# Hybrid decoder step: contiguous weights, late sums in the convolution, spread expert loads, fifteen copied experts

## The chip, the cores and the metric

The kernel runs on all eight cores of one Trainium2 chip. Each core takes one row of the prompt batch (2048 tokens) and 16 sample sequences of 4 tokens, 17 tiles of up to 128 tokens in all; the cores don't exchange data. The metric is the device time of the slowest core, in microseconds (us).

## The reference

For each token row x with a condition row c:

```
mod = silu(c) @ w_ada + b_ada                       # six rows of 1024: sh1, sc1, gt1, sh2, sc2, gt2
n = rms_norm(x, g_mix) * (1 + sc1) + sh1
u, a, g = split(n @ w_in)                           # 512 channels each
ys = S5 recurrence of u (32 groups, 64 complex states), gelu, GLU with w_glu
v = a * sigmoid(g); yc = silu(layer_norm(depthwise_conv31(v) + b_dw))
x = x + gt1 * ([rms_norm(ys) | rms_norm(yc)] @ w_out)
n2 = rms_norm(x) * (1 + sc2) + sh2
x = x + gt2 * sum over 2 of 32 experts: weight * (silu(n2 @ w1) * (n2 @ w3)) @ w2
y = rms_norm(x, g_fin)
```

The states of the recurrence and the last 30 rows of v (`cc_p`, `cc_s`) are outputs too. Each token picks one of four groups of experts and two experts in it.

## The kernel before

The program is a chain of stages. Between two of them `end_stage` puts two barriers of all engines (L1636, L1638), so a stage begins when the last engine of the one before is done. All weights lie in HBM as float32; POOL's DMA queue (q0) casts to bf16 on the way, SP's (q1) copies without a cast.

**Input** (`inp_*`, L148 to L398). POOL loads `w_ada` in pieces of 512 columns into two buffers `wa`: first the four pieces of the scale and shift rows (`ROWS`), the third and fourth only when PE has used a buffer; `w_in` stands between and behind them, then eight more pieces for the other four rows, which go to a scratch tensor. PE makes each row piece with 8 matmuls for the prompt row (`cP`, 128 equal columns) and 8 for the sample rows (`cS`) at L363; DVE adds the bias, which a broadcast DMA has put on 128 partitions (`badaP`, likewise `gmix`), at L303 and finishes the scale at L306. The norms of the first four token tiles (L269, L273) wait for all of this; then come transposes (L345) and x @ `w_in` in blocks `BLKS` of 512, 512, 512, 512 and 64 tokens (L377 on). At the end SP stores `cc_s` and waits for it (L175, L176).

**Convolution** (`conv_*`, L419 to L523). A block has four channel tiles m. For each, PE sums 31 products with diagonal matrices over shifted inputs (taps, L504; the matrices are built by ACT and DVE at the start, L464). ACT evicts with the bias (`xc`, L443), POOL squares (L424), PE sums over channels with a matrix of ones (L510 the values, L516 the squares), DVE and ACT make mean and deviation and normalize, ACT applies silu (L452), POOL squares again (L428), PE sums again (L522, for the rms norm), DVE scales and writes `mergedT`. Each of `xc` and `xq` exists once, and PE's order is taps, the three sums, taps of the next block. Ahead of its squares POOL issues 14 copies `wb_scr<-w` (`cast_halves`, L412), each half of one expert's weights, from float32 to bf16, DRAM to DRAM.

**SSM** (L527 to L964). POOL works out the angles of the recurrence (`ssm_angles_pool`, L551 to L555) in several rounds; behind the second stand ten more copies, later the load of `w_out` (L596).

**Output** (L967 to L1146). Per tile: x1 = x + gate * (merged @ `w_out`) (PE L1126, DVE L1062, L1065), the norm (L1080, L1082), its transposes (L1135) and the router's logits. SP loads `xtD` and stores `x_scr` (L980) and `n_scr`; the buffers turn over every three tiles. POOL issues the loads of the first two experts, `load_w` (L999, 2 MB in bf16) and `load_w2` (L1005, 1 MB), as soon as the modulation rows are in.

**Routing**, then **MoE** (`moe_*`). 48 tiles of up to 256 tokens, in 16 groups of three: two tiles of this group's own experts and one that serves as a further tile of any expert that needs it. PE does L1497 (transposes), L1517 (w1, w3), L1537 (w2). Own weights are loaded by POOL from `w` or, where `copied(j)` holds (j >= 12 and j % 3 == 1), by SP from `wb_scr` (L1371, L1373); the third tile's are always gathered by index as float32 into `s_wf` (L1339) and cast by ACT (L1426) and DVE (L1462). POOL's queue also carries the gathers of token rows (L1155) and the scatter of results (L1346). A last stage combines the results (L1595 on).

## Time and profile before

| | us |
|---|---|
| three runs, median (lowest to highest) | 1754.2 (1753.0 to 1758.6) |
| profiled execution, and its span on core 7, the slowest | 1763.84, 1762.3 |
| spans of cores 0 to 7 | 1717.9, 1743.8, 1712.9, 1738.1, 1716.9, 1738.0, 1740.2, 1762.3 |

| stage, core 7 | ends at | length |
|---|---|---|
| input | 214.7 | 214.7 |
| convolution | 439.3 | 224.6 |
| SSM | 730.0 | 290.7 |
| output | 887.6 | 157.6 |
| routing | 959.6 | 72.0 |
| MoE | 1645.1 | 685.5 |
| last | 1761.7 | 116.6 |

In the convolution the taps of blocks 1 to 4 begin at 268.31, 318.74, 367.92 and 418.05 us. The profile is one execution, taken on the slowest core; its engines are PE (matmul), DVE, ACT, POOL and SP, with a trailing q for an engine's own sequencer. "PEclk" or clock is the granted share of the full TensorE clock. A DMA share is the time that packets took on the core's 16 DMA engines, as a share of all of them. A timeline row holds start, duration, engine, line, operation, out<-in and, in brackets, the idle time before and what ended it.

### The profile page before, as it was taken

The numbers are of one execution on the slowest core, as the hardware profiler recorded it, in microseconds if no ns is written. First come the engines' busy times: TensorE is split into PE (matmuls) and PEld (weight loads), VectorE is DVE, ScalarE is ACT, GpSimd is POOL, SyncE is SP. The second block draws the span as 40 slices with busy tenths as digits, with TensorE's granted clock in tenths as the row PEclk, the third lists the DMA queues.
The fourth block names the chain that finished last, engine by engine and source line by source line (L and its number), as shares of the span: only waits on it lengthen the run. The fifth ranks groups of instructions, "written<-read, shape, count | busy, mean of one in ns | idle before, by whom it ended". The sixth has DMA issues, their size and how long they took to land. (4 is left out here: it accounts for less than half of the span.)

```text
span 1762.3 us, 23555 instructions; the slowest of 8 cores (1712.9 to 1762.3 us)
## 1 busy us (share of the span) xinstructions
...
## 2 busy tenths in 40 slices
...
GB/s 203 130 156 99 84 108 108 110 114 52 102 108 108 96 56 1 104 199 241 162 71 122 250 205 180 178 179 170 177 183 222 243 233 202 192 204 79 181 330 254
DMA packets 76871, 272.85 MB, mean 155 GB/s; under 512 B 26522, under 2 KB 41114, under 8 KB 64756
## 3 DMA queue, kind: packets, MB, share of 16 engines
...
q8 instruction: 70, 1.15, 0.3%
...
## 5 line engine op out<-in xcount | busy, mean ns | idle before, releaser
L1517 PE MATMUL p_gup<-s_xT,s_wsl 128*128 128x256 bf16 x3072 | 350.8, 276 | 2.5 <-DVE s_xT L1488 2.5
L1517 PEld LDWEIGHTS p_gup<-s_xT,s_wsl 128*128 128x128 bf16 x3072 | 304.5, 99 | 54.4 <-issue 8.2
L1537 PE MATMUL p_dnp<-s_wsl,s_hid 128*128 128x512 bf16 x768 | 203.0, 406 | 88.1 <-ACT s_yo L1444 87.5
L1537 PEld LDWEIGHTS p_dnp<-s_wsl,s_hid 128*128 128x128 bf16 x768 | 70.8, 102 | 195.9 <-issue 144.2
L1468 DVE TENSOR_TENSOR s_hid<-p_gup,s_sgs 128x512 bf16<-128x512 f32 x96 | 64.9, 689 | 199.8 <-ACT s_sgs L1431 199.8
L1346 POOL DMA_INDIRECT ys_scr<-s_yo,s_yrow_i x96 | 112.0, 1166 | 119.9 <-DVE s_yo L1481 98.6
L1462 DVE CAST s_wsl<-s_wf 128x3584 bf16<-128x3584 f32 x32 | 64.8, 2025 | 150.2 <-DMA s_wf<-w,s_wrow_i 150.2
L1426 ACT CAST s_wsl<-s_wf 128x2560 bf16<-128x2560 f32 x32 | 74.5, 2327 | 172.8 <-DMA s_wf<-w,s_wrow_i 167.8
L504 PE MATMUL p_cps<-s_gluB,s_diag 128*128 128x512 bf16 x496 | 109.4, 382 | 14.7 <-DVE s_diag L464 14.7
L1155 POOL DMA_INDIRECT s_w_out_b<-n_scr,s_xrow_i x96 | 99.5, 1036 | 66.8 <-PE p_tpx L1497 36.0
L1431 ACT ACTIVATE s_sgs<-p_gup 128x512 f32<-128x512 f32 x96 | 55.7, 595 | 186.8 <-PE p_gup L1517 186.8
L1481 DVE COPY s_yo<-p_dnp 128x512 f32<-128x512 f32 x96 | 66.2, 690 | 99.5 <-PE p_dnp L1537 99.5
L1595 PE MATMUL p_mixG<-s_gG,s_dgG 128*128 128x512 f32 (+1 forms) x136 | 73.2, 693 | 46.1 <-DMA s_gG<-ys_scr 46.1
L1339 POOL DMA_INDIRECT s_wf<-w,s_wrow_i x32 | 33.1, 1035 | 202.4 <-ACT s_wsl L1426 149.6
L504 PEld LDWEIGHTS p_cps<-s_gluB,s_diag 128*128 128x128 bf16 x496 | 48.5, 98 | 75.7 <-issue 18.4
L1444 ACT COPY s_yo<-p_dnp 128x512 f32<-128x512 f32 x96 | 56.6, 590 | 79.8 <-PE p_dnp L1537 79.8
L1126 PE MATMUL p_moD<-s_w_out_b,s_mergedT 128*128 128x512 bf16 (+1 forms) x272 | 68.1, 409 | 6.1 <-PEq L1638 4.3
L999 POOL DMA_DIRECT2D s_wsl<-w x20 | 11.5, 576 | 216.6 <-SPq L1636 138.9
L1595 PEld LDWEIGHTS p_mixG<-s_gG,s_dgG 128*128 128x128 f32 (+1 forms) x136 | 28.6, 219 | 90.4 <-issue 90.4
L1451 ACT COPY s_xT<-p_tpx 128x1024 bf16<-128x1024 bf16 x48 | 48.5, 1009 | 56.5 <-PE p_tpx L1497 56.5
L1497 PE MATMUL p_tpx<-s_identb,s_w_out_b 128*128 128x128 bf16 x768 | 51.5, 221 | 13.9 <-PEq L1638 13.9
L522 PE MATMUL p_stp<-s_xq,s_ones 128*128 128x512 f32 (+1 forms) x40 | 25.2, 800 | 47.4 <-POOL s_xq L428 47.4
...
## 6 DMA issues: line engine op xcount, KB each, us to landing
...
```

Of the source, the lines that this page charges most:

```text
L504: ins = pe.matmul(out, t.diag[:, m, k, :], rhs, start=(k == 0), stop=(k == CW - 1))
L1126: ins = pe.matmul(t.mo[(i % 2) * 2 + h][0:R, :], merged_tile(c, k, i), c.w_out_b[:, k, h * 512:(h + 1) * 512], start=(k == 0), stop=(k == 7))
L1155: pool.indirect_dma_start(out=m.xe[j % 3][:, s, :], out_offset=None, in_=d.n2_scr[:, :], in_offset=bass.IndirectOffsetOnAxis(ap=m.xrow_i[: ...
L1346: pool.indirect_dma_start(out=d.ys_scr[:, :], out_offset=bass.IndirectOffsetOnAxis(ap=m.yrow_i[:, 2 * j + s:2 * j + s + 1], axis=0), in_=t ...
L1426: act.copy(m.wsl[(3 * o + 2) % NB][:, h * HROW + w.start:h * HROW + w.stop], m.wf[:, w]).then_inc(t.wf_act, 1)
L1444: act.copy(t.yo[j % 3][:, s, 0:512], t.dnp[0][:]).then_inc(t.yo_lo, 1)
L1462: dve.tensor_copy(m.wsl[(3 * o + 2) % NB][:, h * HROW + w.start:h * HROW + w.stop], m.wf[:, w]).then_inc(t.wf_dve, 1)
L1468: dve.tensor_tensor(t.hid[j % 2][:, 2 * q:2 * q + 2, :], t.gup[:, 2 * q:2 * q + 2, 256:512], t.sgs[:, 2 * q:2 * q + 2, :], ALU.mult).then_ ...
L1481: dve.tensor_copy(t.yo[j % 3][:, s, 512:1024], t.dnp[1][:]).then_inc(t.yo_hi, 1)
L1517: ins = pe.matmul(t.gup[:, n, x * 256:(x + 1) * 256], w[:, x * 4096 + k * DE + n * 128:x * 4096 + k * DE + (n + 1) * 128], t.xT[j % 2][:, ...
L1537: ins = pe.matmul(t.dnp[h][:], t.hid[j % 2][:, k, s * 128:(s + 1) * 128], w[:, W13 + k * D + h * 512:W13 + k * D + (h + 1) * 512], start=( ...
L1595: ins = pe.matmul(t.mix[i % 2][0:R, h, :], t.dg[i % 3][0:R, k, 0:R], t.g[i % 6][0:R, k, h * 512:(h + 1) * 512], start=(k == 0), stop=(k == 1))
```

## The change

- Layouts on the host: `w_ada`, `w_in`, `w_out` and `w_glu` are stored so that what a partition receives is contiguous in HBM.
- The four row pieces have four buffers `wrow` (the two `wa` and the two `nT`) and are issued at once. `b_ada` and `g_mix` come as single rows; PE adds the bias as a ninth product with K = 1 in float32 and spreads `g_mix` by two such products, which DVE copies. `cst`, `sgn`, `vec4`, `wdw` and the index tables are loaded later, behind the norms of later tiles. `w_in` is split into `w_u` and `w_ag`.
- SP's wait for `cc_p` and `cc_s` stands in the convolution stage.
- Convolution: three PSUM banks for the taps, `xc` and `xq` doubled, both squares by ACT (the first from PSUM), and PE's order is taps m = 0 of a block, the sums of the block before, taps m = 1 to 3, the rms sums of the block before. POOL has only the copies, 13 halves.
- `NCOPY` goes from 12 to 15: `copied(j)` holds from j = 4 on. The SSM stage has 17 halves.
- In the output stage each of the four expert loads waits for a tile: 3, 6, 9 and 12.

```diff
@@ inp_sp
+    sp.dma_start(out=t.grow[:], in_=d.I["g_mix"]).then_inc(t.vec_ld, 16)
+    sp.dma_start(out=t.brow[:], in_=d.I["b_ada"][0:1, 0:2 * D]).then_inc(t.vec_ld, 16)
...
-        if i == 0:
-            sp.dma_start(out=t.badaP[:, D:2 * D], in_=d.I["b_ada"][0:1, D:2 * D].to_broadcast([128, D])).then_inc(t.vec_ld, 16)
-            sp.dma_start(out=t.gmix[:], in_=d.I["g_mix"].to_broadcast([128, D])).then_inc(t.vec_ld, 16)
-        if i == 1:
-            sp.dma_start(out=t.badaP[:, 0:D], in_=d.I["b_ada"][0:1, 0:D].to_broadcast([128, D])).then_inc(t.vec_ld, 16)
         if i == NX - 1:
             sp.dma_start(out=t.bada[:], in_=d.I["b_ada"][0:1, 2 * D:6 * D].to_broadcast([17, 4 * D])).then_inc(t.bada_ld, 16)
+        if i == NX + 1:
             sp.dma_start(out=t.cst[:], in_=d.I["cachef"]).then_inc(t.cst_ld, 16)
+        if i == NX + 5:
...
-    sp.wait_ge(t.cc_st, 32)
...
+def load_ada(pool, d, to, n, sem):
+    pool.dma_start(out=to[:], in_=d.I["w_ada"][n * 128:(n + 1) * 128, :].rearrange("p (k n) -> p k n", k=8)).then_inc(sem, 16)
...
@@ inp_pool
     for n in range(4):
-        if n == 2:
-            pool.dma_start(out=t.w_in_b[:, :, 0:512], in_=d.I["w_in"][:, 0:512].rearrange("(k p) n -> p k n", p=128)).then_inc(t.win_ld[0], 16)
-        if n >= 2:
-            pool.wait_ge(t.row_ready, 2 * (n - 1))
-        pool.dma_start(out=t.wa[n % 2][:], in_=d.I["w_ada"][:, ROWS[n] * 512:(ROWS[n] + 1) * 512].rearrange("(k p) n -> p k n", p=128)).then_inc(t.wa_ld[n % 2], 16)
-    pool.dma_start(out=t.w_in_b[:, :, 512:1536], in_=d.I["w_in"][:, 512:1536].rearrange("(k p) n -> p k n", p=128)).then_inc(t.win_ld[1], 16)
+        load_ada(pool, d, t.wrow[n], ROWS[n], t.wrow_ld[n])
+    pool.dma_start(out=t.w_u[:], in_=d.I["w_in"][:, 0:4096].rearrange("p (k n) -> p k n", k=8)).then_inc(t.win_ld[0], 16)
+    pool.wait_ge(t.row_ready, 2)
+    pool.dma_start(out=t.w_ag[:], in_=d.I["w_in"][:, 4096:].rearrange("p (k n) -> p k n", k=8)).then_inc(t.win_ld[1], 16)
     pool.memset(c.gluB[:, :, 0:CB], 0.0)
     for j in range(8):
         if j >= 2:
             pool.wait_ge(t.mp_ready, j - 1)
         else:
-            pool.wait_ge(t.row_ready, 2 * (j + 3))
+            pool.wait_ge(t.row_ready, 2 * (j + 1))
+            pool.wait_ge(t.tp_ready, 1)
...
@@ inp_dve, inp_pe
-    dve.wait_ge(t.vec_ld, 48)
+    for h in range(2):
+        dve.wait_ge(t.g_ready, h + 1)
+        dve.tensor_copy(t.gmix[:, h * 512:(h + 1) * 512], t.pp[2 + h][:]).then_inc(t.gmix_ready, 1)
+    dve.wait_ge(t.gmix_ready, 2)
     for n in range(4):
-        js, hs = slice(ROWS[n] * 512, (ROWS[n] + 1) * 512), slice(n % 2 * 512, (n % 2 + 1) * 512)
+        hs = slice(n % 2 * 512, (n % 2 + 1) * 512)
         for pi, R in ((0, 128), (1, 64)):
-            to = (t.sc if n < 2 else t.sh)[pi][0:R, hs]
+            row = t.pp[(2 * n + pi) % 4][0:R, :]
             dve.wait_ge(t.row_ready, 2 * n + pi + 1)
-            dve.tensor_tensor(to, t.pp[(2 * n + pi) % 4][0:R, :], t.badaP[0:R, js], ALU.add).then_inc(t.rows_used if n < 2 else t.shift_ready, 1)
             if n < 2:
-                dve.wait_ge(t.rows_used, 2 * n + pi + 1)
-                dve.scalar_tensor_tensor(to, to, 1.0, t.gmix[0:R, hs], ALU.add, ALU.mult).then_inc(t.scale_ready, 1)
+                dve.scalar_tensor_tensor(t.sc[pi][0:R, hs], row, 1.0, t.gmix[0:R, hs], ALU.add, ALU.mult).then_inc(t.rows_used, 1)
+            else:
+                dve.tensor_copy(t.sh[pi][0:R, hs], row).then_inc(t.rows_used, 1)
...
+    pe.wait_ge(t.ones_ready, 1)
+    pe.wait_ge(t.vec_ld, 32)
+    for h in range(2):
+        pe.matmul(t.pp[2 + h][:], c.ones32[0:1, :], t.grow[:, h * 512:(h + 1) * 512], start=True, stop=True).then_inc(t.g_ready, 1)
     pe.wait_ge(t.identb_ready, 1)
     pe.wait_ge(t.cT_done, 3)
     for n in range(4):
-        pe.wait_ge(t.wa_ld[n % 2], 16 * (n // 2 + 1))
+        pe.wait_ge(t.wrow_ld[n], 16)
         for pi, (cc, R) in enumerate(((t.cP, 128), (t.cS, 64))):
+            if n == 1:
+                pe.wait_ge(t.gmix_ready, pi + 1)
             if n >= 2:
                 pe.wait_ge(t.rows_used, 2 * (n - 2) + pi + 1)
+            row = t.pp[(2 * n + pi) % 4][0:R, :]
             for k in range(8):
-                ins = pe.matmul(t.pp[(2 * n + pi) % 4][0:R, :], cc[:, k, :], t.wa[n % 2][:, k, :], start=(k == 0), stop=(k == 7))
-            ins.then_inc(t.row_ready, 1)
+                pe.matmul(row, cc[:, k, :], t.wrow[n][:, k, :], start=(k == 0), stop=False)
+            pe.matmul(row, c.ones32[0:1, 0:R], t.brow[:, ROWS[n] * 512:(ROWS[n] + 1) * 512], start=False, stop=True).then_inc(t.row_ready, 1)
...
@@ copied, cast_halves
-NCOPY = 12
+NCOPY = 15
-    return j >= 12 and j % 3 == 1
+    return j >= 3 and j % 3 == 1
-        e = 2 * (h // 2 + 4) + 1
+        e = 2 * (h // 2 + 1) + 1
-            r = (j // 3 - 4) * 128
+            r = (j // 3 - 1) * 128
...
@@ conv_pool, conv_act
-    cast_halves(pool, d, c, 0, 14)
...
+    cast_halves(pool, d, c, 0, 13)
+def conv_evac_act(act, c, t, bi, m):
+
+    n, w = 4 * bi + m, slice(0, BLKS[bi][1])
+    act.wait_ge(t.cps_ready, n + 1)
+    if bi >= 2:
+        act.wait_ge(t.merged, 4 * (bi - 2) + m + 1)
+        act.wait_ge(t.rms_ready, bi - 1)
+    bias = c.vec4[:, V_BDW, m:m + 1]
+    act.activation(t.xc[bi % 2][m][:, w], t.cps[n % NCPS][:, w], AF.Identity, bias=bias).then_inc(t.xc_ready, 1)
+    act.activation(t.xq[bi % 2][m][:, w], t.cps[n % NCPS][:, w], AF.Square, bias=bias).then_inc(t.xq_ready, 1)
...
+    for bi in range(5):
+        conv_evac_act(act, c, t, bi, 0)
+        if bi >= 1:
+            conv_mean_act(act, c, t, bi - 1)
+        conv_evac_act(act, c, t, bi, 1)
+        if bi >= 1:
+            conv_silu_act(act, c, t, bi - 1)
+        conv_evac_act(act, c, t, bi, 2)
+        conv_evac_act(act, c, t, bi, 3)
+        if bi >= 1:
+            conv_sd2_act(act, c, t, bi - 1)
...
@@ conv_pe
+def conv_sums_pe(pe, c, t, bi):
+
+    w = slice(0, BLKS[bi][1])
+    pe.wait_ge(t.xc_ready, 4 * bi + 4)
+    if bi >= 1:
+        pe.wait_ge(t.sd2_ready, bi)
+    for m in range(4):
+        ins = pe.matmul(t.st1[:, w], c.ones32[:], t.xc[bi % 2][m][:, w], start=(m == 0), stop=(m == 3))
+    ins.then_inc(t.sum_ready, 1)
+    pe.wait_ge(t.xq_ready, 4 * bi + 4)
+    if bi >= 1:
+        pe.wait_ge(t.var_ready, bi)
+    for m in range(4):
+        ins = pe.matmul(t.st2[:, w], c.ones32[:], t.xq[bi % 2][m][:, w], start=(m == 0), stop=(m == 3))
+    ins.then_inc(t.sqsum_ready, 1)
+
+
+def conv_rms_pe(pe, c, t, bi):
+    w = slice(0, BLKS[bi][1])
+    pe.wait_ge(t.sq_ready, 4 * bi + 4)
+    pe.wait_ge(t.mu_ready, bi + 1)
+    for m in range(4):
+        ins = pe.matmul(t.st1[:, w], c.ones32[:], t.xq[bi % 2][m][:, w], start=(m == 0), stop=(m == 3))
+    ins.then_inc(t.rms_ready, 1)
+
+
+def conv_pe(pe, d, c, t):
+    for bi in range(5):
+        conv_taps_pe(pe, c, t, bi, 0)
+        if bi >= 1:
+            conv_sums_pe(pe, c, t, bi - 1)
+        for m in range(1, 4):
+            conv_taps_pe(pe, c, t, bi, m)
+        if bi >= 1:
+            conv_rms_pe(pe, c, t, bi - 1)
+    conv_sums_pe(pe, c, t, 4)
+    conv_rms_pe(pe, c, t, 4)
...
@@ ssm_pool, out_pool
-    cast_halves(pool, d, c, 14, 2 * NCOPY)
+    cast_halves(pool, d, c, 13, 2 * NCOPY)
...
     for j in range(2):
+        pool.wait_ge(t.x1_ready, 6 * j + 3)
         load_w(pool, d, m, j)
+        pool.wait_ge(t.x1_ready, 6 * j + 6)
         load_w2(pool, d, m, j)
...
@@ the conv stage of build()
+            sp.wait_ge(c.cc_st, 32)
...
```

## Rows read from the trace of the kernel before

**Rows 1.** Table by stage, core 7: stretch, length, busy (instructions), clock, DMA share, GB/s.

```profile
0.00:110.00 110.00, 43.90 (x203) 20.07 (x204) 32.32 (x41) 19.84 (x30) 7.65 (x13) 0.80 0.94 179
...
217.00:440.00 223.00, 170.00 (x738) 79.65 (x736) 84.49 (x136) 65.84 (x124) 49.31 (x53) 0.88 0.89 99
```

**Rows 2.** DMA queues (packets, MB, share of 16 engines): 0 to 30, then 30 to 55 us.

```profile
q1 hardware_dynamic: 1466, 5.01, 57.5%
q0 software_dynamic: 1237, 1.25, 33.8%
...
q0 software_dynamic: 2804, 2.83, 77.9%
```

**Rows 3.** Timeline of the head: start, duration, instruction, [idle before <-releaser].

```profile
72.96 1.89 PE L363 MATMUL p_ppA<-s_wa,s_cP 128*128 128x512 bf16 x8 [2.41 <-DMA s_wa<-w_ada]
...
77.75 1.28 DVE L269 SCALAR_TENSOR_TENSOR s_xt<-s_xt,s_rstd,s_modP_sc 128x1024 f32<-128x1024 f32 x1 [0.18 <-DVE s_rstd L261]
```

**Rows 4.** Waits of SP, 195 to 216 us: total, times, longest.

```profile
SPq L176 <- DMA cc_s<-s_gluST: 11.7, 1, 11.7
```

**Rows 5.** Timeline of PE in the convolution, block 1, and the table of its two stretches.

```profile
268.31 26.98 PE L504 MATMUL p_cps<-s_gluB,s_diag 128*128 128x512 bf16 x124
295.12 3.60 PE L510 MATMUL p_stp<-s_xc,s_ones 128*128 128x512 f32 x8
298.56 3.60 PE L516 MATMUL p_stp<-s_xq,s_ones 128*128 128x512 f32 x8
312.51 6.39 PE L522 MATMUL p_stp<-s_xq,s_ones 128*128 128x512 f32 x8 [10.36 <-POOL s_xq L428]
...
268.00:302.00 34.00, 34.00 (x142) 14.97 (x139) 6.78 (x6) 5.32 (x7) 4.64 (x4) 1.00 0.99 110
302.00:319.00 17.00, 6.64 (x11) 2.63 (x11) 10.65 (x10) 5.15 (x6) 5.23 (x4) 0.60 0.95 104
```

**Rows 6.** Casts: q0 at 217 to 419 and 474 to 611; POOL's timeline; its drain.

```profile
q0 software_dynamic: 896, 22.02, 98.3%
...
q0 software_dynamic: 624, 15.73, 100.8%
...
473.24 5.24 POOL L412 DMA_DIRECT2D wb_scr<-w  x10
494.62 1.89 POOL L551 TENSOR_TENSOR s_fang<-s_fd,s_cidx 128x1024 f32<-128x1024 f32 x1 [16.14 <-ACT s_ctab L615]
...
L1636 POOLq DRAIN  x1: 48159/48159/48159, 749.0 to 749.0; - x1
```

**Rows 7.** Output stage: q0 at 755 to 797, q1 at 817 to 872; waits; SP's timeline.

```profile
q0 software_dynamic: 539, 5.69, 80.8%
...
q1 hardware_dynamic: 3535, 10.49, 59.5%
...
DVE s_x1D L1062 <- DMA x_scr<-s_x1D: 29.8, 3, 18.2
...
746.12 0.47 SPq L980 DMA_DIRECT2D x_scr<-s_x1D  x1
...
817.44 0.42 SPq L980 DMA_DIRECT2D x_scr<-s_x1D  x1
...
871.84 0.47 SPq L980 DMA_DIRECT2D x_scr<-s_x1D  x1
```

**Rows 8.** MoE: groups 1 to 3 and 4 to 14; queues from 1149; waits from 1149.

```profile
998.00:1149.00 151.00, 107.91 (x863) 78.08 (x861) 41.67 (x51) 42.36 (x51) 50.69 (x52) 0.86 0.93 184
1149.00:1595.00 446.00, 401.46 (x3171) 289.70 (x3169) 152.41 (x187) 155.69 (x187) 177.95 (x173) 0.95 0.80 202
...
q1 hardware_dynamic: 3600, 36.18, 23.0%
q0 software_dynamic: 21104, 53.52, 56.9%
...
ACT s_wsl L1426 <- DMA s_wf<-w,s_wrow_i: 99.3, 11, 12.0
```

More of the change, by code:

```diff
@@ L174, in inp_sp @@
     sp.wait_ge(t.tail_cp, 8)
-    sp.dma_start(out=d.O["cc_s"], in_=c.gluST[:]).then_inc(t.cc_st, 16)
-    sp.wait_ge(t.cc_st, 32)
+    sp.dma_start(out=d.O["cc_s"], in_=c.gluST[:]).then_inc(c.cc_st, 16)
     sp.wait_ge(t.mod_st, 16)
@@ L288, in inp_dve @@
     dve.memset(c.halfpi[:], math.pi / 2)
[L289 removed]
+    dve.memset(c.ones32[:], 1.0).then_inc(t.ones_ready, 1)
     dve.wait_ge(c.ident_ld, 16)
@@ L376, in inp_pe @@
             for k in range(8):
-                ins = pe.matmul(t.pp[(n + m) % 4][:, 0:bw], t.w_in_b[:, k, m * 128:(m + 1) * 128], nT[:, k, 0:bw], start=(k == 0), stop=(k == 7))
+                ins = pe.matmul(t.pp[(n + m) % 4][:, 0:bw], t.w_u[:, k, m * 128:(m + 1) * 128], nT[:, k, 0:bw], start=(k == 0), stop=(k == 7))
             ins.then_inc(t.u_ready, 1)
@@ new lines, in conv_silu_act @@
+def conv_silu_act(act, c, t, bi):
+    w = slice(0, BLKS[bi][1])
+    for m in range(4):
+        x, q = t.xc[bi % 2][m][:, w], t.xq[bi % 2][m][:, w]
+        act.wait_ge(t.cent, 4 * bi + m + 1)
+        act.activation(x, x, AF.Silu, scale=c.vec4[:, V_LNG, m:m + 1], bias=c.vec4[:, V_LNB, m:m + 1]).then_inc(t.silu_ready, 1)
+    act.wait_ge(t.sqsum_ready, bi + 1)
+    for m in range(4):
+        x, q = t.xc[bi % 2][m][:, w], t.xq[bi % 2][m][:, w]
+        act.wait_ge(t.silu_ready, 4 * bi + m + 1)
+        act.activation(q, x, AF.Square).then_inc(t.sq_ready, 1)
@@ L431, in conv_act, with conv_sd2_act @@
+def conv_sd2_act(act, c, t, bi):
+    w = slice(0, BLKS[bi][1])
+    act.wait_ge(t.rms_ready, bi + 1)
+    if bi >= 1:
+        act.wait_ge(t.merged, 4 * bi)
+    act.activation(t.rs2[:, w], t.st1[:, w], AF.Sqrt, scale=1.0 / 512, bias=c.epsc[:, :]).then_inc(t.sd2_ready, 1)
 def conv_act(act, d, c, t):
@@ L459, in conv_dve, with conv_merge_dve @@
+def conv_merge_dve(dve, c, t, bi):
+    own = t.dve_own
+    b0, bw = BLKS[bi]
+    w = slice(0, bw)
+    dve.wait_ge(t.sd2_ready, bi + 1)
+    dve.reciprocal(t.rs2[:, w], t.rs2[:, w]).then_inc(own.sem, own.up())
+    dve.wait_ge(own.sem, own.n)
+    for m in range(4):
+        dve.wait_ge(t.silu_ready, 4 * bi + m + 1)
+        dve.scalar_tensor_tensor(c.mergedT[:, 4 + m, b0:b0 + bw], t.xc[bi % 2][m][:, w], c.vec4[:, V_GOC, m:m + 1], t.rs2[:, w], ALU.mult, ALU.mult).then_inc(t.merged, 1)
 def conv_dve(dve, d, c, t):
-    own = t.dve_own
@@ new lines, in conv_dve, with conv_taps_pe @@
+    for bi in range(5):
+        conv_norm_dve(dve, c, t, bi)
+        conv_merge_dve(dve, c, t, bi)
+def conv_taps_pe(pe, c, t, bi, m):
+    b0, bw = BLKS[bi]
+    n = 4 * bi + m
+    if n >= NCPS:
+        pe.wait_ge(t.xc_ready, n - NCPS + 1)
+        pe.wait_ge(t.xq_ready, n - NCPS + 1)
+    cps = t.cps[n % NCPS]
+    for k in range(CW):
+        if bi == 0:
+            q = m * CW + k
+            pe.wait_ge(t.diag_act if q % 2 else t.diag_dve, q // 2 + 1)
+        if bi < 4:
+            rhs, out = c.gluB[:, m, b0 + k:b0 + k + bw], cps[:, 0:bw]
+        else:
+            rhs, out = c.gluS[:, m, :, k:k + TS], cps[:, 0:bw].rearrange("p (t b) -> p b t", t=TS)
+        ins = pe.matmul(out, t.diag[:, m, k, :], rhs, start=(k == 0), stop=(k == CW - 1))
+    ins.then_inc(t.cps_ready, 1)
```

173 lines of the change are left out of this document (62 added, 111 removed).

## Prediction

> **What bounds the kernel now.** I read the spans of the cores first: core 7 is the slowest and the next one ends 18.6 us before it (1762.3 against 1743.8), so core 7 stays the one to watch. The profiled execution took 1763.84 us, 1.5 us more than its span and 9.6 us more than the median of 1754.2; sums are made in the profile and 9.6 us are taken off at the end. Second, the page's 40 slices and the table by stage [rows 1]: no engine is busy throughout. In the first 110 us DMA is at 0.94 and PE busy 44 us; in the convolution PE is busy 170 of 223 us while DMA is at 0.89. The barriers of `end_stage` forbid a gain in one stage from hiding a loss in another, so I go stage by stage, and in each ask which wait ends last.
>
> **Input, front part.** PE's last row product begins at 72.96 after a wait for `wa`, and DVE's first normalization follows at 77.75 [rows 3]. What delays them is traffic: up to 30 us the queues take 57.5% and 33.8% of the DMA engines, then 77.9% go to POOL's queue [rows 2]. The casting loads move 2.83 MB in 25 us x 0.779 = 145 GB/s of full occupancy, in packets of 1 KB. The change does three things here: it drops three broadcasts of 512 KB, moves 960 KB of `cst` and the small tables behind the norms, and makes every weight load contiguous per partition, with all four row loads issued at once. What must land before the last row is then 4 x 1.05 = 4.2 MB of weights and 3.1 MB of `xt`. For long packets the nearest row is the casting load of expert weights: 5.69 MB in 42 us x 0.808 = 168 GB/s [rows 7], so 25.0 us; `xt` at q1's own 5.01 MB in 30 x 0.575 = 291 GB/s [rows 2] takes 10.8 us; with 3 us before anything flows, 39 us. Last row piece, 3.3 us for its prompt part at the low clock and 1.9 for the rest, and an eviction: rows ready at 46 instead of 77.5, so **-31 us**. New work: two K=1 products for `gmix` and two evictions, done while the weights are under way (PE and DVE are idle there), and eight K=1 bias products at about the 0.4 us of a 512-column one, 0.8 us of them on the last row's path; DVE's separate bias add goes. `w_u` lands 6.2 us after the rows and `w_ag` 12.5 us later, near 58, ahead of its use (the transposes and the u products of block 0 last to 64). Bounds: -24, if the weights stay at 145 GB/s (29.0 us for 25.0, rows at 50) and another 3 us go to the two new steps ahead of the norms; -37, if the `xt` tiles yield to the weights in the engines, so that the rows are ready at 40. The 107 us behind it, PE busy 91 of them, stay as they are: `cst` and tables now fall among loads that use 0.53 of the engines.
>
> **Input, end.** PE's last work ends at 200.8, SP waits 11.7 us for the store of `cc_s` [rows 4], and the stage ends at 214.7. The wait goes to the convolution, where SP has nothing queued behind it but the stage's end. What is late next is PE's and DVE's drain at 202, so **-12** (-10 to -12, as the `mod_scr` store of 3 us earlier may show).
>
> **Convolution.** Now a block is taps 26.98, sums 3.60 twice, then 10.36 us idle for POOL's squares, then the rms sums at 6.39 [rows 5]; 50.2, 49.2 and 50.1 us for blocks 1 to 3. The change puts sums of block b-1 behind the first 31 taps of block b and its rms sums behind the last ones, gives `xc` and `xq` two sets, and moves the squares to ACT. I followed each wait: ACT has 8 evictions and squares, two `Sqrt`, 4 `Silu` and 4 squares, 15.6 us per block, DVE 17, both under PE's 37.4. The three PSUM banks turn over every 6.7 us, an eviction pair needs 1.2. So a block is PE-bound: 26.8 + 7.05 + 3.5 = 37.4. Stage: taps of block 0 28.5 + 1.5 start, 3 x 37.4 = 112.2, then 46 from the end of block 3's taps to the barrier (now 44.5, as block 4 is short and its chain of norm, silu, squares has no cover): 188. POOL's queue is the second clock. The 14 cast halves, 22.02 MB, take 202 us x 0.983, 14.2 us each and 14.4 with gaps [rows 6]. POOL's `DRAIN` at a barrier waits for POOL's own transfers: the one behind the four expert loads of the output stage started at 749.0 and lasted 48.16 us [rows 6], until 797.2, when those loads were in. So the stage can't end before its casts. 13 halves end at 13 x 14.4 + 1.3 = 189. Both say 189 to 190.5 against 224.6, **-34** (-28 if a half takes 14.8 beside the denser PE reads, -37 at the PE sum alone).
>
> On the clock: the taps run at granted clock 1.00 (2.4 GHz) on this core, 26.98/124 = 217 ns each, and the 17 us behind them at 0.60 [rows 5]; without the idle the level should stay up, and the cheaper 3.6 us form of the rms sums is my value (6.39 the other end, +3 per block). The Trainium skill ("TensorE: Matmul & The Clock Gate", Part 1: The HAM clock gate) says that a peak-current limiter puts a whole die at 13/16 of the clock within 5 to 20 us of a third core starting dense matmuls; by it a block would be 37.4 x 16/13 = 46.0 and the stage 26 us longer. The trace does not agree so far: these 34 us of dense taps, which every core runs in the same stage, show 1.00.
>
> **SSM.** Times here are those of the trace before, as nothing else in the stage is edited. The casts are issued at 473.2 and flow from 474.6; 15.73 MB in 137 us x 1.008 are 10 halves at 13.8 us [rows 6]. 17 halves end at 474.6 + 17 x 13.7 to 14.4 = 708 to 719, and `w_out`, FIFO behind them, needs 2.1 MB / 168 GB/s = 12.5 us more: 720 to 732. Today the stage ends at 730.0, by when POOL's queue must be empty. **0**, with +10 as the upper end (casts dearer beside the SSM's own stores). Seven issues more are 3.7 us at 5.24/10 each, inside the 16.14 us for which POOL idles next [rows 6].
>
> **Output stage.** Four expert loads issued at 747.8 to 749.4 share the engines with stores and `xt` loads: the landing of `x_scr` holds DVE up three times, 29.8 us [rows 7], and q0 takes 80.8% while the hardware queue gets 18.6%. In the steady part a tile's 1.15 MB use 59.5% of 6.04 us [rows 7], 3.6 us of the engines. Waiting for `x1_ready` 3, 6, 9, 12 puts one load in each interval of three tiles, 18 us: 10.8 + 12.5 = 23.3 us of DMA with an 18 us supply when a `load_w` falls there (5 us over, twice), 10.8 + 6.2 = 17 with a `load_w2` (fits). Today eight tiles take 71.3 us, 746.12 to 817.44, and the next nine 54.4, 6.04 each [rows 7], so 71.3 - 48.3 = 23 to 24 us are lost; by the surplus some 9 would still be, 14 to 15 come back: **-15** (-5 if `x_scr` still waits out one load of 12.5 us behind the packets of POOL's queue, -22 if the supply carries it all). `load_w2` of j=1 starts near tile 12 and lands before the stage's end, so POOL's drain holds nothing.
>
> **MoE.** Three tiles need PE for 3 x 11.64 = 34.9 us. Groups 1 to 3, with no copied expert, take 151 us, DMA at 0.93, clock 0.86; the next 11, with one copied expert each, take 446, 40.5 each, DMA 0.80, clock 0.95 [rows 8]. Per copied expert q1 moves 3.3 MB at 36.18 MB/(446 x 0.23) = 353 GB/s, 8.9 us, where the cast load takes 18.7 of q0, so the three groups are spared 29 of their 151 us of DMA time. By times 3 x (50.3 - 40.5) = 29 too; groups 1 to 3 also hold the first gathers and the `wb_scr` wait, so I take **-26** (-15 to -30). Routing and the final stage touch no edit: 0.
>
> **Sum.** -31 - 12 - 34 + 0 - 15 - 26 = -118. 1763.8 - 118 = 1646 in the profile, 1636 as a median.
>
> **The rivals.**
> 1. *The head stays DMA-bound*: layouts don't speed the casting loads, and four at once share what two did. For it: 0.94 share [rows 1]. Against it: 2.5 MB less must move ahead of the rows, and the queue that gave 168 GB/s had packets of 5.69 MB/539 = 10.6 KB [rows 7], the one with 145 GB/s 1.0 KB [rows 2]. The front gains nothing: 1636 + 31 = 1667.
> 2. *POOL's drains hold the stages*: each cast 1.5 us dearer beside PE's denser reads and, in the SSM, 17 x 15.9 + 12.5 ends at 757, 27 after the stage's end now. Convolution 13 x 1.5 less the slack of 1.5 = +18, SSM +27: 1681. For it: 0.983 and 1.008 [rows 6], no slack. Against it: the casts go no slower where PE is busy.
> 3. *The clock*: a block at the mean 0.88 of the stage now [rows 1], 42.5, +5 x 3 and 1 more: 1652.
> 4. *Copied experts bring nothing in groups 1 to 3* because ACT and DVE wait for the gathered row anyway, 99.3 us in the later groups too [rows 8]: +26, 1662.
> 5. *The sign turns*: POOL is held at issuing when more than so many transfers are under way. 17 halves stand ahead of the angles of the recurrence; these began at 494.62, 16 us after a wait for ACT and not for DMA [rows 6]. If the issue of the last cast waited for most of the queue, they would begin near 709, +215: 1636 + 215 = 1851. It decides from the 11th cast on, since 10 issues took 5.24 us. Against it: 14 in the convolution took 8.1 us.
>
> **How the numbers follow.** Forecast .63, rivals in order .12, .10, .05, .08, .02. 1636 is the forecast's own sum; its own ends, half of the terms' bounds together, are 1618 to 1655. The range reaches to 1612 below (front, output and MoE at their ends together) and to 1672 above, which takes in rivals 1, 3 and 4 and leaves out 2 and 5 and the worst of the rest, .06: .18 in all. A measurement here tells 0.3% from no change, 5 us: faster .96 (all but rival 5 and an unseen mishap), same .01, slower .03.
>
> **What would show each step.** Front: the last L363 products near 42 and the first DVE norm before 50. Input end: no wait of SP for `cc_s`, the stage's end 1 to 2 us behind the last PE drain, near 171. Convolution: taps of consecutive blocks 37.4 us apart, rms sums at 3.6 us, granted clock above 0.95, POOL's drain short. SSM: the cast's last packet before the last engine's work; a POOL drain of over 5 us is rival 2. Output: waits of DVE for `x_scr` under 15 us. MoE: groups 1 to 3 near 41 us. The prediction is wrong if the input stage ends after 185, if the angles of the SSM start later than now, or if groups 1 to 3 still take over 48.

## The result: 1685.6 us, 58% of the gain that was forecast

The changed kernel takes 1685.63 us in the median of 4 runs (1682.16 to 1695.67), the kernel before 1753.62 (1746.58 to 1758.58). The ratio is 0.9629, 95% interval 0.9583 to 0.9675: 68 us less, where 118 were forecast, and outside the range on record (1612 to 1672). Some executions of every kernel are slower at a lower granted clock on one die; they count in the medians, but ratios and intervals leave them out.

The table by stage of the kernel after, core 7, answers to [rows 1, 8]; its columns are the same:

```profile
0.00:60.00 60.00, 36.74 (x125) 14.28 (x126) 19.71 (x28) 11.11 (x15) 4.86 (x13) 0.84 0.96 190
60.00:110.00 50.00, 30.44 (x143) 13.33 (x142) 14.41 (x16) 13.73 (x24) 0.53 (x1) 0.74 0.58 142
110.00:203.00 93.00, 80.84 (x507) 38.84 (x504) 39.87 (x58) 35.89 (x61) 5.91 (x7) 0.96 0.55 97
203.00:395.00 192.00, 166.01 (x740) 79.93 (x740) 78.21 (x142) 84.66 (x168) 7.53 (x13) 0.91 0.97 107
395.00:703.00 308.00, 140.47 (x1412) 81.55 (x1412) 202.58 (x248) 88.51 (x108) 151.20 (x93) 0.64 0.88 103
703.00:844.00 141.00, 118.97 (x680) 85.88 (x680) 91.09 (x121) 58.61 (x86) 2.78 (x5) 0.85 0.83 221
844.00:916.00 72.00, 7.32 (x38) 4.70 (x38) 51.27 (x88) 1.76 (x3) 18.60 (x13) 0.52 0.35 93
916.00:1556.00 640.00, 571.21 (x4608) 417.62 (x4608) 222.21 (x272) 228.14 (x273) 254.49 (x245) 0.96 0.78 203
```

The convolution (203 to 395) shrank while its PE share rose from 0.76 to 0.86, but the SSM behind it now takes 308 us. One core is not enough to book this: before, the MoE stage alone differed by 44 us between cores. So stages are compared by the median over the eight cores, read from the rows of the barriers (a barrier ends a stage):

| us | input | conv | SSM | output | routing | MoE | final |
|---|---|---|---|---|---|---|---|
| before | 214.4 | 226.1 | 290.7 | 159.1 | 70.9 | 653.1 | 116.2 |
| after | 203.1 | 191.8 | 309.3 | 146.1 | 70.7 | 636.5 | 117.2 |
| measured | -11.3 | -34.3 | +18.6 | -13.0 | -0.2 | -16.6 | +1.0 |
| forecast | -43 | -34 | 0 | -15 | 0 | -26 | 0 |

The stages' medians sum to -56; the median of the cores' times up to the last barrier fell by 63, from 1737.5 to 1674.2, and the slowest core's by 68. The convolution and the output stage came close to the forecast. The missing 62 us are 32 of the input stage, 19 of the SSM, 9 of the MoE and 3 of the rest, so the experiments go there first. They ran on four chips, on which the kernel before took 1761.38, 1753.25, 1752.81 and 1757.16 us; each ratio is to the kernel before on the same chip. A stage that an experiment does not edit shows how far its median moves by itself: in nine profiles with the same MoE code it is 627.6 to 636.5, in seven with the same SSM code 307.2 to 311.4. The 636.5 of the table is the longest of its nine, so a difference in the MoE is known to some 9 us only.

### The profile page after: what moved, and what is told of

It reads as the page before. It is cut to its first block and busy times, and to the rows that moved or that the text cites. A ratio compares the mean times of both kernels' runs of the same rounds, so it can differ in the third digit from the quotient of the medians.

```text
span 1694.1 us, 23465 instructions; the slowest of 8 cores (1657.0 to 1694.1 us)
## 1 busy us (share of the span) xinstructions
PE 1239.0 (73%) x8386; PEld 766.9 (45%) x8386; DVE 784.4 (46%) x1058; ACT 558.2 (33%) x823; POOL 447.6 (26%) x390
## 5 line engine op out<-in xcount | busy, mean ns | idle before, releaser
L1206 PE MATMUL p_moD<-s_w_out_b,s_mergedT 128*128 128x512 bf16 (+1 forms) x272 | 72.8, 429 | 7.4 <-PEq L1718 4.3
L923 PE MATMUL p_ssm<-s_ident,s_W 128*128 128x128 f32 x32 | 13.6, 424 | 62.5 <-DVE s_Wq L836 42.2
L1577 PEld LDWEIGHTS p_tpx<-s_identb,s_w_out_b 128*128 128x128 bf16 x768 | 47.6, 99 | 13.9 <-issue 12.9
## 6 DMA issues: line engine op xcount, KB each, us to landing
s_gG<-ys_scr SPq DMA_DIRECT2D x16, 1024.0 KB, 10.7
```

What stands on the lines that cost most here:

```text
L1206: ins = pe.matmul(t.mo[(i % 2) * 2 + h][0:R, :], merged_tile(c, k, i), c.w_out_b[:, k, h * 512:(h + 1) * 512], start=(k == 0), stop=(k == 7))
L1577: ins = pe.transpose(t.tpx[s][:, k, :], m.xe[j % 3][:, s, k * 128:(k + 1) * 128], c.identb[:])
```

## Experiments

### The input stage: rows in time, then tiles late

The rows came as forecast, and then the work behind them waited. Timeline of core 7 after (start, duration, instruction, [idle before <-releaser]):

```profile
45.90 1.29 DVE L271 SCALAR_TENSOR_TENSOR s_xt<-s_xt,s_rstd,s_modP_sc 128x1024 f32<-128x1024 f32 x1 [0.18 <-DVE s_rstd L263]
48.67 0.33 SPq L157 DMA_DIRECT2D s_xt<-x_all  x1
59.69 2.72 PE L389 MATMUL p_ppA<-s_nT,s_w_u 128*128 128x512 bf16 x6 [2.37 <-ACT s_nT L227]
...
85.27 1.06 ACT L214 ACTIVATE s_junkA<-s_xt 128x1024 bf16<-128x1024 f32 x1 [23.65 <-DMA s_xt<-x_all]
88.66 1.87 PE L398 MATMUL p_ppA<-s_nT,s_w_ag 128*128 128x512 bf16 x4 [19.23 <-ACT s_uT L243]
```

DVE's first normalization is at 45.90 (forecast 46; 77.75 before, [rows 3]). But there are six buffers for `xt`: the loads of tiles 6 and 7 (counted from 0), which the sums of squares of block 1 need, are issued from 48.67 on, when the norm has freed a buffer, and tile 6 lands near 85. ACT waits 23.65 us for it, with the evictions of block 0's u products (L243) behind this in its program, and so the gate products start at 88.66, 12 us earlier than the 100.70 of before instead of 31. PE ends its work of the stage at 191.7 against 201.3.

Why 36 us for a tile of 512 KB? In the kernel before the same tile was issued at 80.5, after the late rows too, and landed at 88.0, though the engines were as full there. Its queues from 80 to 100 us (packets, MB, share of 16 engines):

```profile
q0 software_dynamic: 1909, 2.29, 78.6%
q1 hardware_dynamic: 576, 2.10, 31.2%
```

The difference is already there at the start. The queues between 17 and 30 us, of the kernel before and then of the one after:

```profile
q1 hardware_dynamic: 650, 2.46, 64.8%
q0 software_dynamic: 650, 0.65, 38.1%
```

```profile
q0 software_dynamic: 241, 1.71, 79.9%
q1 hardware_dynamic: 243, 0.93, 21.7%
```

While both queues are full they move the same number of packets, 650 and 650, then 241 and 243 (238 to 246 on every core). So the bytes go with the length of a packet: the new weight layout made POOL's packets 7 KB for 1 KB, and SP's queue, mostly 4 KB packets, fell from 2.46 to 0.93 MB in the 13 us. By the Trainium skill ("DMA: Bandwidth & Descriptors", Queues, rings and completion order) an engine goes round its queues packet by packet; the two pairs of counts agree. Not all of the 36 us is explained by this: from 80 to 85 us the 16 engines together are busy 6% of the time, and the last packets of tile 6 are still under way. Some engine lags there; the trace does not tell the engines apart, so why stays open.

**e1_nx8**: eight buffers for `xt`, their room taken from `cst` and the sigmoid tiles.

```diff
-NX = 6
+NX = 8
 ...
```

> The changed kernel with eight token tile buffers in the input stage instead of six, so that all tiles of blocks 0 and 1 are issued at the start; nothing else is edited but where three small tiles lie. Theory A: the rows came 32 us earlier, as forecast, but the gain was given back because tiles 6 and 7 could only be issued at 48.7 us, landed at 85 behind two more weight loads and `cst`, and ACT stood in front of its evictions waiting for them (23.6 us), so that PE waited 19.2 us. Then tiles 6 and 7 land before 60, PE's 19 us wait falls under 6 us, and the input stage is 10 to 16 us shorter: 187 to 193 of 202.8 for PE's last work plus the store behind it. Rival B: the stage is held by the sum of what must be moved in it, whatever the order; then the row pieces and the weights `w_ag` come later by what the tiles come earlier and the stage is within 3 us of 202.8.

Ratio 0.959 (0.9549 to 0.9632), input stage 194.1, -9.0, a little under the 10 to 16 expected. The gate products start at 73.19 on core 7 (69.6 to 73.9 over the cores), so the late tiles are shown as the cause of 15.5 of the 19 us by which they were late. PE's last work ends 10.8 us earlier there; the other 5 are lost behind the first gate product, where PE waits 5.5 us for ACT and DVE instead of 1.0.

**e8_ada**: `w_ada` in its old layout, with packets of 1 KB, all else as after.

```diff
-    ... in_=d.I["w_ada"][n * 128:(n + 1) * 128, :].rearrange("p (k n) -> p k n", k=8)
+    ... in_=d.I["w_ada"][:, n * 512:(n + 1) * 512].rearrange("(k p) n -> p k n", p=128)
```

> The changed kernel with `w_ada` alone in its old layout: packets of 1 KB for its twelve loads. In the trace of the changed kernel and in the one before, the two queues have nearly the same ratio of packets in the first 30 us (563 to 472 and 1466 to 1237), so their bytes go with the length of their packets. Theory A: with 1 KB packets the six `xt` tiles land near 17 us instead of 32 to 36, the four row pieces a few us later (4.2 MB at 145 GB/s), so that the rows are ready at 47 to 50 instead of 45, and the input stage, which tiles 6 and 7 hold, is within 3 us of 203. Rival B: the layout is what brought the rows forward by 32 us; then they come after 60 and the stage is 10 us longer or more.

Ratio 0.9658 (0.9585 to 0.973). Neither expectation held. On core 0 the sixth tile, issued at 5.7, lands at 21.9 instead of 60.7: the length of POOL's packets alone sets this. The rows are ready near 69 instead of 45 and the gate products start at 92.17, yet the stage takes 201.0 (197.8 to 204.7), no longer than after. The layout of `w_ada` is worth 24 us on the rows, where the forecast gave the longer packets only 4 (29.0 for 25.0), and nothing on the stage: what it gives the rows it takes from the tiles.

**e2_mod**: SP's wait for the store of `mod_scr` moved to the convolution. The forecast had allowed 2 us for it; the waits of SP after, 180 to 206 us, show it:

```profile
SPq L175 <- DMA mod_scr<-s_bada: 9.4, 1, 9.4
SPq L1800 <- DMA cc_s<-s_gluST: 1.1, 1, 1.1
```

```diff
-    sp.wait_ge(t.mod_st, 16)      # end of the input stage
+    sp.wait_ge(c.mod_st, 16)      # end of the convolution
+    dve.wait_ge(c.mod_st, 16)     # before mergedT is written over it
```

> The changed kernel with SP's wait for the `mod_scr` store moved from the end of the input stage into the convolution, as the wait for `cc_s` was; DVE waits for it ahead of its first write to `mergedT`, which lies over the stored tile. Theory: the stage's last 9.4 us are this wait alone (PE's last work ends at 191.7, the stage at 202.8), so the input stage ends at 193 to 194, 9 to 10 us earlier, and the convolution stays at 192 us. Rival: the tile's store only takes turns with that of `cc_s`, and the convolution's casts start in the same traffic; then the stage ends earlier but the convolution is longer by most of it, as its casts are its second clock, and the total moves under 3 us.

Ratio 0.9625 (0.9595 to 0.9654). Input 194.8, -8.3, but convolution 196.6, +4.8, so 3.5 are left of the 8, close to what the rival expected (under 3). In the changed kernel the wait of 11.7 us for `cc_s` [rows 4] was gone, and the next one in line held the stage to 202.8; it is worth 8. In the convolution the casts become the later clock: on cores 0, 5 and 7 they end 195.2 to 196.6 us after the stage's start, where DVE is done at 189.7 to 191.0.

### The convolution: the order, not the squares

Timeline of PE in the kernel after, core 7:

```profile
246.62 20.28 PE L561 MATMUL p_cps<-s_gluB,s_diag 128*128 128x512 bf16 x93
266.74 3.60 PE L587 MATMUL p_st<-s_xq,s_ones 128*128 128x512 f32 x8
270.17 6.87 PE L561 MATMUL p_cps<-s_gluB,s_diag 128*128 128x512 bf16 x31
276.88 3.60 PE L572 MATMUL p_st<-s_xc,s_ones 128*128 128x512 f32 x8
280.31 3.60 PE L578 MATMUL p_st<-s_xq,s_ones 128*128 128x512 f32 x8
283.74 20.27 PE L561 MATMUL p_cps<-s_gluB,s_diag 128*128 128x512 bf16 x93
```

A block is 283.74 - 246.62 = 37.1 us (forecast 37.4), without an idle time, and the rms sums of L587 take 3.60 instead of 6.39 [rows 5].

**e7_order**: sums and rms sums of a block again behind its own taps, in PE's order and in ACT's; the squares stay on ACT, and so do the doubled buffers.

```diff
-        conv_taps_pe(pe, c, t, bi, 0)
-        if bi >= 1: conv_sums_pe(pe, c, t, bi - 1)
-        for m in range(1, 4):
+        for m in range(4):
             conv_taps_pe(pe, c, t, bi, m)
-        if bi >= 1: conv_rms_pe(pe, c, t, bi - 1)
+        conv_sums_pe(pe, c, t, bi)
+        conv_rms_pe(pe, c, t, bi)
 ...
```

> The changed kernel with the convolution's order undone alone: PE does taps of a block, its sums, its rms sums, then the next block, and ACT the same in its order; doubled buffers, three banks and squares by ACT stay. Theory A: the order is the gain, since it alone covers PE's wait for the chain of mean, deviation, silu and squares; then a block is 26.8 + 7.0 + 10 to 12 idle + 4 to 6 = 48 to 50 us and the stage 222 to 228 us instead of 192. Rival B: half of the idle time was POOL's two square passes (1.04 us each, four of them behind silu), so ACT's squares keep a good part of the gain: a block of 43 to 45 us and a stage of 205 to 212.

Ratio 0.9942 (0.9909 to 0.9976); convolution 244.2, beyond both expectations and 18 us over the kernel before. PE in block 2:

```profile
315.70 26.98 PE L553 MATMUL p_cps<-s_gluB,s_diag 128*128 128x512 bf16 x124
343.82 3.67 PE L564 MATMUL p_st<-s_xc,s_ones 128*128 128x512 f32 x8 [1.15 <-ACT s_xc L444]
347.33 3.60 PE L570 MATMUL p_st<-s_xq,s_ones 128*128 128x512 f32 x8
364.82 5.73 PE L579 MATMUL p_st<-s_xq,s_ones 128*128 128x512 f32 x8 [13.89 <-ACT s_xq L468]
```

PE waits 13.89 us for ACT's second squares, where it waited 10.36 for POOL's [rows 5], and a block takes 54.7. With the old order the other edits, squares on ACT among them, cost the stage 18 us; the later sums are worth 52.

The second clock of the stage held too. The drains of POOL at the barriers of 163 and 209 us (shortest/median/longest in ns):

```profile
L1716 POOLq DRAIN  x2: 15402/100514/185626, 163.3 to 208.8; - x2
```

The long one begins at 208.8 and lasts 185.6 us, until the 13th half is in. It ends at 394.4, DVE's last work about 1 us before it: two clocks, one end.

### The SSM: casts beside PE's code

Nothing of the SSM's engine work was edited and POOL's drain at its end lasts 2.3 us, so the casts do not hold the barrier, yet the stage is 18.6 us longer. By first and last matmul of each line, core 7 loses 3 us up to L996, 8 in L996 to L1002 (35 us for 27), 3 in L1005 and L1010 (5 for 2) and 3 behind. Over the cores the dense stretch, from the first matmul of L1002 to the last of L1010, takes 43.8 us in the median (40.1 to 48.3) and took 29.2 (28.6 to 30.1) before: it holds 15 of the 19 us. PE there, 594 to 634 us, kernel after:

```profile
599.12 0.61 PE L1002 MATMUL p_ssm<-s_Hst,s_CC 128*32 128x256 bf16 x6 [3.79 <-issue]
...
622.77 1.47 PE L996 MATMUL p_ssm<-s_uT,s_T 128*128 128x512 bf16 x6 [2.39 <-issue]
...
633.21 0.30 PE L1010 MATMUL p_ssm<-s_h0b,s_CC 128*32 128x16 bf16 x17 [2.88 <-issue]
```

"Issue" means that PE waited for nothing that the profile shows, in the midst of one stretch of matmuls. The queues of the same stretch (591 to 636) hold a hint:

```profile
q0 software_dynamic: 215, 5.08, 103.4%
q1 hardware_dynamic: 170, 0.07, 0.8%
q8 instruction: 4, 0.07, 0.7%
```

There is a queue for instructions, on the same engines: packets of 16 KB, one every 7 to 10 us where this stretch runs undisturbed (e3). In the trace three of them run at 596.65 to 597.57, 619.84 to 621.45 and 630.66 to 631.98, and PE goes on 1.2 to 1.6 us behind each. A packet of the casts takes an engine 4.7 us here (median). The reading is that the code stands behind such packets; which engine a packet is on, and whose code it holds, the trace does not say.

**e3_copy12**: three experts fewer, 12 as before; 13 halves in the convolution, 11 in the SSM.

```diff
-NCOPY = 15
+NCOPY = 12
-    return j >= 3 and j % 3 == 1
+    return j >= 12 and j % 3 == 1
 ...
```

> The changed kernel with twelve copied experts from the fourth group on, as before: 13 halves in the convolution and 11 in the SSM stage instead of 17. Theory A: the SSM stage lost 17 us (290.7 to 307.7 on core 7) because PE's unrolled code is fetched through the same DMA engines as the casts, which now reach into the phase from 591 us on; PE stands still there three times, 3.8, 2.4 and 2.9 us, with nothing to wait for. With 11 halves the casts end near 584, these pauses are gone and the stage is 11 to 14 us shorter, about 294 to 296 us. In the MoE groups 1 to 3 go back to 130 to 138 us on most cores, 15 to 20 us more than now, so the total moves by less than 10 us. Rival B: the SSM stage got longer by its early part or by something else of the change; then it stays above 303.

Ratio 0.9675 (0.9606 to 0.9744). SSM 294.0, -15.3, with the dense stretch at 29.2 again; MoE 652.1, +15.6. The queues at 591 to 636 us, where the casts are now done early and no pause is left:

```profile
q0 software_dynamic: 159, 2.10, 28.9%
q1 hardware_dynamic: 288, 0.28, 1.9%
q8 instruction: 5, 0.08, 0.7%
```

**e10_copy6**: six experts copied, 12 halves in the convolution and none in the SSM.

```diff
-NCOPY = 15
+NCOPY = 6
-    return j >= 3 and j % 3 == 1
+    return j >= 30 and j % 3 == 1
 ...
-    cast_halves(pool, d, c, 0, 13)
+    cast_halves(pool, d, c, 0, 12)
-    cast_halves(pool, d, c, 13, 2 * NCOPY)
```

> The changed kernel with six copied experts (the last six groups), 12 halves, all of them in the convolution, and none in the SSM stage: what the SSM stage takes with no cast under way at all, and what a copied expert is worth in groups 4 to 9, where it was there before too. Theory A (only PE's fetch of code in the stretch behind 591 us is disturbed): the SSM stage is as with eleven halves, 291 to 294 us. Rival B (casts slow the whole stage): under 286. MoE: a copied expert was worth 4 to 5 us a group in groups 1 to 3 (652 to 636 as medians of the cores, 5.2 a group); nine groups more without it give 636 + 47 = 683 if each is worth the same, under 665 if only the first groups, with the first gathers, need it.

Ratio 0.983 (0.9774 to 0.9887). SSM 294.3, as with 11 halves, and the dense stretch takes 29.4; MoE 679.7. So casts cost the SSM nothing while DVE and POOL carry it (the recurrence up to 590 us), and 15 us where the dense PE code of 591 to 635 runs. The next six experts bring 27.6/6 = 4.6 us each. The three of groups 1 to 3 bring 15.6/3 = 5.2 by the 636.5 of the kernel after, and up to (652.1 - 627.6)/3 = 8 by the shortest of the nine profiles with the same MoE code.

**e6_late**: 2 halves ahead of the first angles, 11 behind the second, the last 4 at the first gated tile, that is behind the dense stretch.

```diff
+    cast_halves(pool, d, c, 13, 15)
 ...
-    cast_halves(pool, d, c, 13, 2 * NCOPY)
+    cast_halves(pool, d, c, 15, 26)
 ...
+            if bi == 0 and m == 0:
+                cast_halves(pool, d, c, 26, 2 * NCOPY)
```

> The changed kernel with the 17 halves of the SSM stage placed otherwise: 2 ahead of the first angles (their traffic idled until 432 us), 11 behind the second as before, and 4 behind `w_out`, when the first GLU tile is gated, past the stretch where PE stood still for code. Theory A (code is fetched behind the casts in the stretch from 591 to 635 us): no cast is under way there, the three pauses of PE are gone, and the stage is 10 to 15 us shorter than with all 17 together, 295 to 300 us, with the MoE unchanged at 630 to 640; the whole is 10 us faster. Rival B (the casts slow the stage wherever they stand, by their bandwidth): under 4 us. A part of A's gain is lost if the late four, 57 us of transfers from about 643, end behind the last engine, which POOL's drain would show.

Ratio 0.957 (0.9506 to 0.9635). SSM 298.6 (292.8 to 301.8), -10.7, with all 15 experts; the dense stretch takes 32.7, and one pause of 3.24 us is left on core 7, before 598.46. Same halves, other place.

**e5_glu**: `w_glu` back in its old layout, for the 3 us that come before the dense stretch.

```diff
-    ... in_=d.I["w_glu"].rearrange("p (k n) -> p k n", k=4)
+    ... in_=d.I["w_glu"].rearrange("(k p) n -> p k n", p=128)
```

> The changed kernel with only `w_glu` in its old layout, so that its load at the start of the SSM stage goes in short packets again. Of the SSM stage's 17 to 18 us more, 15 went with the six halves; 3.3 us are left with eleven halves (294.0 against 290.7 as a median of the cores). Theory A: they are lost at the stage's start, where the small parameter loads of SP (`didx` and what stands ahead of it) take turns, packet by packet, with the load of `w_glu`, and its packets are now 4 KB instead of 1 KB: the waits for `didx` were 7.8 and 9.5 us before and are 11.9 and 13.5 now. Then they go back to 8 and 9.5 and the stage is 3 to 4 us shorter, 305 to 306. Rival B: another cause; then they stay.

Ratio 0.9623 (0.9559 to 0.9688). SSM 308.9: the layout is not it. Nor are the casts: in the median of the cores the dense stretch begins 196.8 us into the stage before, 198.7 after and 198.9 with no cast in the stage (e10). These 2 to 3 us stay open.

### The output stage

**e4_together**: the waits for `x1_ready` of the expert loads dropped.

```diff
-        pool.wait_ge(t.x1_ready, 6 * j + 3)
-        pool.wait_ge(t.x1_ready, 6 * j + 6)
```

> The changed kernel with the four expert loads of the output stage issued together again at its start. Theory: spreading them is worth what was forecast, 15 us; the stage goes from 141 to 150 us (137 to 150 over the cores) back to 157 to 164, with DVE's waits for `x_scr` near 30 us. Rival: the spread gave nothing and the stage got shorter because `w_out` and the casts of the SSM stage left the queue empty; then it stays under 152.

Ratio 0.9748 (0.9712 to 0.9785), stage 162.4 (156.6 to 164.3) against 146.1: +16. The wait of DVE for `x_scr` in the output stage, kernel after and then this one (total, times, longest), answers to the 29.8 of [rows 7]:

```profile
DVE s_x1D L1142 <- DMA x_scr<-s_x1D: 7.7, 2, 5.9
```

```profile
DVE s_x1D L1140 <- DMA x_scr<-s_x1D: 27.6, 3, 14.4
```

### Routing: a memset that holds DVE

Not in the forecast, as nothing was edited there. After, DVE and POOL in the routing:

```profile
845.72 10.98 DVE L1296 TENSOR_SCALAR s_ohg<-s_eg 128x68 f32<-128x68 f32 x1
846.16 5.32 POOL L1246 MEMSET s_w_out_b<- 128x2048 bf16 x3
851.40 5.24 POOL L1247 MEMSET s_wf<- 128x6144 f32 x1
```

A comparison of 68 columns takes 10.98 us and ends with the last memset, at 856.7. In the kernel before the same instruction took 10.98 us too.

**e11_memset**: POOL waits for this result first.

```diff
+    pool.wait_ge(t.ohg_ready, 1)
```

> The changed kernel with one wait more: in the routing stage POOL's memsets (10.6 us) wait for DVE's one-hot of the group. The last combination's routing stage took 60.2 us instead of 70.7 on all cores, which nobody had forecast. Theory A: in every kernel so far DVE's comparison of 128x68 elements takes 10.96 us instead of 0.2, as it begins while POOL's memsets run and is held until they end; two cast issues ahead of the memsets had only moved them behind it. Then the wait alone gives 60 to 61 us here, with no cast in the stage, and the comparison takes 0.2 us. Rival B: the two casts do it in another way (DMA busy, code); then it stays at 70 to 71.

Ratio 0.96 (0.9571 to 0.9628); routing 59.9 (59.0 to 61.7), -10.8, on every core. The same instruction:

```profile
871.65 0.20 DVE L1297 TENSOR_SCALAR s_ohg<-s_eg 128x68 f32<-128x68 f32 x1
```

The Trainium skill ("SBUF — State Buffer", SBUF: two separate sides) says that POOL's instructions and some kinds of DVE's take a shared port pair, that whichever starts first holds it for its whole instruction, and that the other blocks. The blocking agrees: 10.98 us beside the memsets, 0.20 without. The order does not: by the profile the comparison started 0.44 us ahead of the first memset, and it was held through four of them, not one. The ratio to the kernel before moves by 0.3%, some 5 us, and its interval overlaps that of the kernel after, so the gain is shown in the stage and not in the total.

### Together

**e9_all**: e1 and e2, halves as 12 in the convolution, 2 ahead of the first angles, 11 behind the second, 3 at the first gated tile and 2 in the routing, ahead of the memsets.

```diff
-    cast_halves(pool, d, c, 0, 13)
+    cast_halves(pool, d, c, 0, 12)
 ...
+    cast_halves(pool, d, c, 12, 14)
-    cast_halves(pool, d, c, 13, 2 * NCOPY)
+    cast_halves(pool, d, c, 14, 25)
 ...
+                cast_halves(pool, d, c, 25, 28)
 ...
+    cast_halves(pool, d, c, 28, 2 * NCOPY)
```

> All that the runs pointed to, on the changed kernel: eight token tile buffers, SP's wait for the `mod_scr` store in the convolution, and the 30 cast halves placed by where DMA idles and PE fetches no code: 12 in the convolution, 2 ahead of the first angles and 11 behind the second in the SSM stage, 3 behind the first gated tile, 2 in the routing stage behind its expert load (DMA idles there from 863 to 902 us on core 7). Theory: input 194 less 8 = 186; convolution 190 to 191, as its casts are no longer the later clock (they were with 13 halves beside the store of `cc_s`: 196.6); SSM 298; output 145, routing 71, MoE 630, last 116: 25 to 32 us faster than the changed kernel, a ratio of 0.942 to 0.950 to the kernel before. For the 3 us at the start of the SSM stage: with 12 halves the casts end some 8 us ahead of it; if the wait for `didx` goes back from 13.5 to 9.5 us, it was the tail of the casts. Rival: the input stage's gain returns in the convolution, whose casts start beside two stores, and the total gains only what the late placement gave, 10 us (0.957).

1639.41 us, ratio 0.9358 (0.9321 to 0.9394): 2.7% below the kernel after, and more than was expected (0.942 to 0.950). Input 179.5, convolution 190.4 (e2's cost there is gone, as 12 halves end 177 us into the stage), SSM 297.0, MoE 632.0. Routing fell to 60.2 unasked: POOL issues two casts first, and DVE's comparison takes 0.20 us before the memsets start.

**e12_all_memset**: e9 and e11 together (e9's edits and `+    pool.wait_ge(t.ohg_ready, 1)`).

> All of the combination of before (eight tile buffers, the moved `mod_scr` wait, 12 + 2 + 11 + 3 + 2 halves) with that wait in addition. Theory: nothing more is to be had, as the memsets had already moved: routing 60 us, the whole within 0.5% of the combination's 1639 us, a ratio of 0.932 to 0.940 to the kernel before. Rival: the order by chance held only for some cores or runs; then this one is faster by up to 10 us and its runs lie closer together.

1650.85 us, ratio 0.9368 (0.9326 to 0.941), routing 60.2: the same as e9 within the intervals. The two edits remove one and the same collision.

## Why the prediction missed

- **Rows of the input stage, -31: right** in size (45.9 for 46), but partly by luck: its bound for short packets, rows at 50, is refuted by the 69 of e8. The step that failed is the next sentence, "The 107 us behind it ... stay as they are". The rows were one of two inputs of the work behind them. The other, the next `xt` tile, is issued 2.8 us behind the first norm in both kernels, but landed 7.5 us after its issue before and 36 us now. The forecast priced `xt` at its own 291 GB/s and missed that longer packets in one queue slow the other. Of 31 us some 12 reached the first gate product and 9.6 PE's end; eight buffers give back 15.5 and 10.8 (e1). Rival 1, the head that stays DMA-bound, is the near one: its reason (layouts don't speed the loads) was false, its place right.
- **End of the input stage, -12: mis-sized.** 2.3 measured. `cc_s` no longer held it, `mod_scr` did: the forecast named that store and gave it 2 us at most. It is 8 (e2), of which the convolution takes back 5. The forecast also read PE's last work at 200.8, where PE's drain begins; the work ends at 201.3.
- **Convolution, -34: right**, both clocks (37.1 a block; casts until 394.4), with the rms sums at 3.60. The doubt about the clock falls: with taps and sums running on all eight cores from 246 to 320 us the granted clock is 1.00 on each. The limiter to 13/16 of the Trainium skill ("TensorE: Matmul & The Clock Gate", Part 1: The HAM clock gate), by which a block would be 46.0, did not show. Rival 3 is out.
- **SSM, 0: wrong.** The step looked at the end of the casts and at POOL's issues, and took DMA traffic beside an engine that uses no DMA for free. The stage took 18.6 us more. 15 of them lie in one dense stretch of PE's matmuls; they go when the casts go from there (e3, e10), and 11 of them when the casts only stand elsewhere (e6). That it is PE's code that comes late is read from the timing of the instruction queue. Rivals 2 and 5 are out: the drain lasts 2.3 us, and the angles behind the casts began at 453.0, 58.0 us into the stage (55.3 before).
- **Output, -15: right.** Measured -13; with the loads together 16 are lost again (e4).
- **MoE, -26: mis-sized.** 16.6 in the table and 15.6 by e3, both with the longest of the nine profiles; by the shortest it is 25.5 and 24.5. The forecast lies just above this. The 50.3 us a group [rows 8] were read on core 7, the dearest of the eight; over the cores the sums of groups 1 to 3 were 130.2 to 151.5 before and are 109.9 to 131.4 now. Group 1 still takes 50.5 on core 7. Its windows of groups 1 to 3 and of the later ones:

```profile
955.00:1086.00 131.00, 108.14 (x863) 78.44 (x862) 41.60 (x51) 42.18 (x51) 49.24 (x48) 0.92 0.83 202
1086.00:1490.00 404.00, 374.23 (x3067) 275.77 (x3065) 147.68 (x180) 151.48 (x181) 173.68 (x169) 0.99 0.85 215
```

131 us instead of 151: the DMA share fell from 0.93 to 0.83, as the mechanism asked. Rival 4, that the copies bring nothing there, is out: groups 1 to 3 take 134.1 us in the median of the cores before, 132.3 in e3 and 122.7 after.

The part of the change that adds copied experts nets little in this placement: +15.3 in the SSM for -15.6 to -24.5 in the MoE, and the whole times of e3 and of the kernel after (0.9675 and 0.9629) have intervals that overlap.

Two small slips move no term: block 1 of the convolution took 50.4 us before, not 50.2, and 3.3 MB at 353 GB/s are 9.3 us, not 8.9.
